# Moving vector work at the openings and group ends of a two-layer decoder step

## What was changed

The token sums of the first two hidden pairs of a layer go from VectorE to Pool, at the ends of stages 0 and 1. The blocks of these pairs are split later (all but their first blocks one stage later), and VectorE makes the first result sum of units 0 and 1 in the unit's own stage, ahead of those blocks. Where a group closes and the first output unit starts, x is added from its product 1 first. In retention's first two heads the second key part is scaled ahead of the rotations. In the last gated group the sample states' products move from the last projection to between the last two blocks of the output product.

```diff
             if not following:
-                between[5, 1], between[5, 3] = between[5, 1][1:], between[5, 3] + [state_sample]
+                between[5, 1] = between[5, 1][1:]
...
                     for k in range(2 * ns, 2 * ns + 2):
                         unit(n + k, u + k, hin, NB, ks=[block], before=mixed)
+                    if block == NB - 2:
+                        state_sample()
...
# ScalarE, feed-forward
+                if c in (1, 2):
+                    for what in ("t1", "b2", "t234"):
+                        blocks_high(2 * c - 2, what)
...
-                for j, _, _ in steps if c <= 1 else ():
-                    blocks_high(j, "b1")
-                    blocks_high(j, "t1")
                 if ahead:
                     lift(ahead, 6)
-                for j, _, _ in steps if c <= 1 else ():
-                    blocks_high(j, "b2")
-                    blocks_high(j, "t234")
+                if c <= 1:
+                    blocks_high(2 * c, "b1")
...
# VectorE, feed-forward
+                if new and new.kind == "out" and closes(old):
+                    add_half(new, 1, 0, 1)
                 if old:
-                    first_sum(old)
+                    if c > 2:
+                        first_sum(old)
                     low(old, 3)
...
                 if new:
-                    if new.kind == "out":
+                    if new.kind == "out" and not closes(old):
                         add_half(new, 1, 0, 1)
                     low(new, 2)
...
+                if c == 2:
+                    for what in ("t1", "b2", "t234"):
+                        blocks_low(2, what)
...
                 if c <= 1:
                     if old:
+                        for what in ("t1", "b2", "t234"):
+                            blocks_low(0, what)
                         last_of_sums(old)
                     low(ahead, 5)
-                    for j, _, _ in steps:
-                        for t in (1, 2, 3, 4):
-                            hidden_sum(j, t)
-                    low(new, 4)
-                    for j, _, _ in steps:
-                        blocks_low(j, "b1")
-                        blocks_low(j, "t1")
                     if old:
                         third_sum(old)
+                    first_sum(new)
+                    low(new, 4)
                     low(ahead, 6)
-                    for j, _, _ in steps:
-                        blocks_low(j, "b2")
-                        blocks_low(j, "t234")
+                    blocks_low(2 * c, "b1")
                     continue
...
# VectorE, retention: queries_keys
+            if projected:
+                scaled(rv[:, 1, :], u + 3)
             rotate_first(u, rz, rq, 1)
             rotate(u, R, rz, rq, "rot_q0", 1, 1)
             rotate_first(u, rv, rk, 3)
-            scaled(rv[:, 1, :], u + 3)
+            if not projected:
+                scaled(rv[:, 1, :], u + 3)
...
# Pool, feed-forward: the four sums of a pair, now called for c = 0 and 1
+            def hidden_sums(j):
...
+                nc.gpsimd.tensor_tensor(dst[0], src[0], src[1], ALU.subtract).then_inc(S("hsum"), 1)
+                pool.wait_ge(S("hsum"), done + 1)
+                nc.gpsimd.tensor_tensor(dst[1], src[2], dst[0], ALU.subtract).then_inc(S("hsum"), 1)
+                nc.gpsimd.tensor_tensor(dst[2], src[2], src[0], ALU.subtract).then_inc(S("hsum"), 1)
+                pool.wait_ge(S("hsum"), done + 2)
+                nc.gpsimd.tensor_tensor(dst[3], src[3], dst[1], ALU.subtract).then_inc(S("hsum"), 1)
...
                 if ahead:
                     weight_sum(ahead, 3)
+                if c <= 1:
+                    hidden_sums(2 * c)
```

More of the change, by code:

```diff
@@ L2209, in rotate, with queries_keys @@
             nc.vector.tensor_tensor(dst[:, 0, :], dst[:, 0, :], rtd[:, :], ALU.subtract).then_inc(S(done), 1)
-        def queries_keys(n, u, R, norm_steps=None):
+        def queries_keys(n, u, R, norm_steps=None, projected=False):
             tail = norm_steps or [lambda: None] * 4
@@ L2322, in retention_head @@
                          [lambda: (new_states(3, 0), new_states(3, 1), centred()), gated, normed,
-                          lambda: dve.wait_ge(S("rgate"), count("rgate", R(4, 4)))])
+                          lambda: dve.wait_ge(S("rgate"), count("rgate", R(4, 4)))], projected=not before_last)
             turned = lambda: rotate(u + 8, lambda k, per: R(k + per, per), rv, rk, "rot_k0", 2, 3)
@@ L2618, in weight_sum @@
                 nc.gpsimd.tensor_tensor(out_[:, c], in0[:, c], in1[:, c], op).then_inc(S("sum"), 1)
+            def hidden_sums(j):
+                src = [hb[:, j // 2 % 2, b, :] for b in range(4)]
+                dst = [hsum[:, b, :] for b in range(4)]
+                done = 4 * (9 * f + j // 2)
+                if j == 0:
+                    pool.wait_ge(S("unit"), u + HEAD)
+                past(pool, "hb_low", 5 * (9 * f + j // 2))
+                pool.wait_ge(S("head_gated"), HEAD // 2 * f + j + 2)
+                nc.gpsimd.tensor_tensor(dst[0], src[0], src[1], ALU.subtract).then_inc(S("hsum"), 1)
[4 more added lines that the diff above has]
+                nc.gpsimd.tensor_tensor(dst[3], src[3], dst[1], ALU.subtract).then_inc(S("hsum"), 1)
             w = units[0]
```

## The computation

```python
for i in range(DEPTH):
    x = x + 0.5 * swiglu(rmsnorm(x, norm_ffn1[i]), ffn1_w_in[i], ffn1_w_out[i])
    h = rmsnorm(x, norm_mix[i])
    m, ... = mixer_hgrn2_gla(h, ...) if i % 2 == 0 else mixer_retention(h, ...)
    x = x + m
    x = x + 0.5 * swiglu(rmsnorm(x, norm_ffn2[i]), ffn2_w_in[i], ffn2_w_out[i])
    gate = jax.nn.sigmoid(rmsnorm(x, norm_ple[i]) @ ple_w_gate[i])
    x = x + gate * (p[i] @ ple_w_proj[i])
return rmsnorm(x, norm_final), states...

def swiglu(x, w_in, w_out):
    a, b = jnp.split(x @ w_in, 2, axis=-1)
    return (jax.nn.silu(a) * b) @ w_out
```

## Baseline

| | before |
|---|---|
| time, median of 3 | 2829.83 us |
| profiled execution, its own time | 2832.15 us |
| span | 2829.0 us |
| TensorE matmul busy | 2693.5 us (95%) |
| VectorE busy | 1859.9 us (66%) |
| ScalarE busy | 1282.0 us (45%) |
| Pool busy | 1328.1 us (47%) |
| mean granted TensorE clock | 0.980 |

### Profiler output for the unedited kernel

How to read it: one execution, slowest core, us unless ns; L and a number is a source line. 1 busy time by engine, 2 the same in 40 slices (tenths; PEclk the granted TensorE clock), 3 DMA queues, 4 the chain that set the end, 5 groups by cost and what they waited for, 6 DMA issues and landing times.

```text
span 2829.0 us, 52285 instructions
## 1 busy us (share of the span) xinstructions
PE 2693.5 (95%) x19158; PEld 2553.0 (90%) x19158; DVE 1859.9 (66%) x2876; ACT 1282.0 (45%) x2311; POOL 1328.1 (47%) x1451
## 2 busy tenths in 40 slices
PE   7999999999899999998899999999999999899997
PEld 7899999898889999998899998787887789899997
DVE  7878866764547887758878864352635257878764
ACT  5565554222135566545565652222222225565552
POOL 3677743433225777613677753120302114677730
PEclk9999999999889999999999999999999999999999
DMA  3223332221022323232233223332323322223321
GB/s 129 79 88 104 95 98 72 69 69 54 32 67 69 99 88 95 86 106 68 69 102 96 90 95 141 127 105 87 117 104 132 104 89 73 86 87 105 94 98 50
DMA packets 109044, 255.71 MB, mean 90 GB/s; under 512 B 12496, under 2 KB 37216, under 8 KB 108800
## 3 DMA queue, kind: packets, MB, share of 16 engines
q1 hardware_dynamic: 96192, 206.73, 23.1%
q0 software_dynamic: 12608, 45.75, 4.4%
HBM read 227.65 MB, written 24.77 MB: 89 GB/s over the span
## 4 chain that ended last, share of the span: by engine, by line
PE 60%; DVE 8%; issue 3%; ACT 3%; POOL 1%; DVEq 0%; ACTq 0%; POOLq 0%
PE ps L997 27%; PE ps L568 13%; PE ps L590 12%; PE ps L853 1%; ACT wh L1127 1%; PE ps L917 1%; DVE ff_hidden_sums L2002 1%; PE ps L861 1%; DVE wl L1645 1%; PE ps L838 1%; ACT ps L1296 1%; DVE ff_x_low L1878 1%; PE ps L927 1%; PE ps L881 1%; PE ps L937 1%
## 5 line engine op out<-in xcount | busy, mean ns | idle before, releaser
L1899 DVE TENSOR_TENSOR wl<-ps,wh 128x512 fp32r<-128x512 f32 (+1 forms) x480 | 303.3, 632 | 147.1 <-ACT ps L1296 80.3
L1645 DVE TENSOR_TENSOR wl<-raw,wh 128x1024 fp32r<-128x1024 f32 x169 | 226.7, 1341 | 202.3 <-ACT wh L1127 201.4
L1127 ACT ACTIVATE wh<-raw 128x1024 fp32r<-128x1024 f32 x169 | 178.4, 1056 | 398.1 <-PE ps L568 204.5
L997 PE MATMUL ps<-ff_x_high,wh 128*128 128x288 f32 x1152 | 340.7, 296 | 1.4 <-DVE ff_c L1927 1.4
L997 PE MATMUL ps<-ff_x_low,wh 128*128 128x288 f32 x1152 | 341.0, 296 | 0.0
L997 PE MATMUL ps<-ff_x_high,wl 128*128 128x288 f32 x1152 | 340.1, 295 | 0.0
L590 PE MATMUL ps<-xh,wh 128*128 128x288 f32 x1248 | 298.9, 321 | 16.6 <-DVE wl L1645 11.2
L1296 ACT ACTIVATE ps<-ff_w_sums 128x512 f32<-128x512 f32 (+1 forms) x352 | 190.8, 551 | 246.5 <-POOL ff_w_sums L2618 246.1
L997 PE MATMUL ps<-ff_x_high,ff_more_high 128*128 128x288 f32 x864 | 256.2, 297 | 22.9 <-ACT ff_snap_a L1313 16.0
L590 PE MATMUL ps<-xh,wl 128*128 128x288 f32 x1248 | 271.3, 299 | 0.0
L590 PE MATMUL ps<-xl,wh 128*128 128x288 f32 x1248 | 270.1, 299 | 0.0
(11 more groups left out here) (345 smaller groups left out, 7377.8 us busy)
## 6 DMA issues: line engine op xcount, KB each, us to landing
raw<-in_w SPq DMA_DIRECT2D x169, 512.0 KB, 3.5
raw<-in_w SPq DMA_DIRECT2D x288, 256.0 KB, 2.6
raw<-in_w SPq DMA_DIRECT2D x192, 192.0 KB, 2.4
rS<-in_s_ret POOLq DMA_DIRECT2D x28, 512.0 KB, 6.8
out_ret_s<-rS POOLq DMA_DIRECT2D x28, 512.0 KB, 3.7
x<-in_xT SPq DMA_DIRECT2D x8, 288.0 KB, 6.4
out_yT<-x SPq DMA_DIRECT2D x8, 288.0 KB, 2.2
S<-in_s_hgrn POOLq DMA_DIRECT2D x4, 512.0 KB, 3.6
```

What stands on the lines that cost most here:

```text
L997: last = nc.tensor.matmul(bank(w, q), lhsT=slot(w, q, wt)[:, t], rhs=rhs, start=(k == 0 and (wt, r) == (0, 0) and q in (1, 5, 2)), stop=(k ...
L1127: nc.scalar.activation(wh[:, n.mod(2), :], raw[:, r, :], ACT.Copy).then_inc(S("hi_made"), 1)
L1645: nc.vector.tensor_tensor(wl[:, n.mod(2), :], raw[:, n.mod(NRAW), :], wh[:, n.mod(2), :], ALU.subtract)\
L1899: nc.vector.tensor_tensor(slot(w, q, 1)[:, c], src[:, c], slot(w, q, 0)[:, c], ALU.subtract)\
```

## On the chip

Change in run time: -0.17%.

| | before | after |
|---|---|---|
| time, median of 15 runs each | 2827.88 us | 2823.34 us |
| ratio after / before | | 0.9983 (95% interval 0.9976 to 0.9991) |
| profiled execution, its own time | 2832.15 us | 2823.34 us |
| its span | 2829.0 us | 2819.9 us |
| mean granted TensorE clock | 0.980 | 0.982 |

The kernel became faster by 0.17%, 4.8 us of 2828 (by the interval 2.5 to 6.8 us), against the 37 us forecast (2829.83 to 2793 us). Helper lines stand one to five lines later than before: L997 is L999, L1936 is L1937.

What follows compares the result with a forecast made beforehand. TensorE, busy for 95% of the span, was taken to bound the kernel. Terms of 24 + 4 + 8 + 2 = 38 us, less one or two for Pool slowing VectorE, gave 2793 us, range 2783 to 2808 us.

Steps and rivals of the forecast that it cites:

- The openings of the feed-forward layers: Four feed-forward openings: hidden sums on Pool and unit sums before blocks win 6 of TensorE's 7.6 idle us each, 24 us.
- strongest way to the other side: Openings: Pool's added sums delay weight sums, VectorE delivers weight lows late; 5 us lost each, about 2836 us; slower 0.04.
- Adding x first at group ends: Group ends inside the openings: TensorE's four 0.7 us waits for an add to x shrink, giving back 4 us.
- The key part scaled first in retention: Retention, two 4.7 us waits: scaling the key part before four rotations frees the bank about 4 us sooner, twice, 8 us.
- The sample states' products: Last gated group: state products that hold the norm's matmul past its squares move into a later wait, giving 2 us.

## Afterwards

### Why the prediction was wrong

The direction was right, and the time of 2823 us lies outside the range of 2783 to 2808 us: of 38 us counted, about 5 came. Term by term:

- **The openings of the feed-forward layers, 24 us forecast, 0.7 measured.** The main cause of the outcome is that the hidden sums cost more on Pool than they do on VectorE: 12.4 us over the four layers. The first half of the argument held: with the unit sums ahead of the block splits the snapshot waits (16.0 us) vanished. What failed is that the sums would be free on Pool, because Pool idles 5.72 us near where they go. Their size was right (3.3 and 3.5 us for four, against an estimate of 3 to 4), the place was not. In the kernel before, Pool's idle runs from the end of this cast, at 1370.33, to 1376.05:

```profile
1369.49 0.84 POOL L2594 CAST wh<-ff_w_sums 128x512 fp32r<-128x512 f32 x1
```

  VectorE's next low waits for that cast, and the sums were put ahead of it; VectorE, relieved of 5.1 us in the opening, idled for it 2.79 and 3.69 us. With the sums put back on VectorE and all else of the change kept, the four layers' stretches of units (from a layer's first block product to its tail) are 12.4 us shorter than in the changed kernel and the kernel takes 2810.25 us, though VectorE is then busier than in either kernel. TensorE's listed waits in the units' products fall from 36.5 to 26.5 us. Of these 3.1 us per layer the place ahead of the cast is 1.2 us (the sums put behind it on Pool gave that back); the other 1.9 stay in that second place too. Pool's later casts are then late, with VectorE idle 1.89 us for one of them; how the 1.9 us divide was not separated. The prediction had named nearly this as its strongest way to the other side (Pool's sums delay its work on the weight sums, VectorE delivers the next lows late, 5 us lost per opening) and gave a slower kernel a chance of 0.04. So the mechanism was seen and held unlikely; it came, at 3.1 us per layer.
- **A second cost, not forecast: the later splits.** The change moves the second pair's block splits into the stage in which TensorE waits for VectorE's gated product, and that product stands behind them: the wait grew from 1.3 to 5.0 us in an opening. Putting them back in the earlier stage, with the sums on VectorE too, brought the wait down to 1.2 us in the whole span and the stretches 5.4 us further down; the rest turned into waits for a snapshot and an add to x. The account of the four layers, in sums: unit sums first, with the first pair's splits later, 18.5 us won (1248.2 to 1229.7 us); the later splits of the second pair 5.4 lost; the sums on Pool 12.4 lost; 0.7 left. The parts were taken out one after the other, in one order only. Even the best of these kernels won 18.5 us here and not 24: the last 5 us of the count came in none of them.
- **Adding x first at group ends, 4 us forecast, nothing measured.** The condition asks that a unit of the output product follow directly on the unit that closes a group. Groups close with hidden tiles 5, 11, 17 and 21, but a part's output units come after tiles 6, 12 and 18, so the condition never holds and the old order stays, as the changed kernel's timeline of VectorE at a group end shows: the sum first, then x, and behind them the low.

```profile
1493.38 0.45 DVE L1928 TENSOR_TENSOR ff_c<-ps,ff_snap_z 128x288 f32<-128x288 f32 x1
1493.74 0.45 DVE L1909 SCALAR_TENSOR_TENSOR x<-ps,x 128x288 f32<-128x288 f32 x1
1494.23 0.56 DVE L1900 TENSOR_TENSOR wl<-ps,wh 128x384 fp32r<-128x384 f32 x1
```

  The eight waits of 0.7 us are all still there. The step that failed was to take the edit's text for what runs, without walking the order of units.
- **The key part scaled first in retention, 8 us forecast, nothing measured.** The bank did come free 4 us sooner (4.7 us of wait became 0.7), but the four rotations now stand ahead of the first add to x, which frees the bank of the next unit. The step that failed was to count the earlier bank as time won, without asking what frees the one after it. VectorE's and TensorE's timelines of the changed kernel:

```profile
1853.96 0.74 DVE L1656 TENSOR_TENSOR rv<-ps,rinv 128x576 f32<-128x576 f32 x1
1854.63 1.30 DVE L2202 TENSOR_TENSOR rq<-rz,cosT 128x576 f32<-128x576 f32 x1
1855.85 1.98 DVE L2209 TENSOR_TENSOR rtd<-rz,sinT 128x576 f32<-128x576 f32 x1
1857.86 1.85 DVE L2211 TENSOR_TENSOR rq<-rq,rtd 128x576 f32<-128x576 f32 x1
1859.63 0.75 DVE L2202 TENSOR_TENSOR rk<-rv,cosT 128x576 f32<-128x576 f32 x1
1860.30 0.74 DVE L1660 SCALAR_TENSOR_TENSOR x<-ps,x 128x576 f32<-128x576 f32 x1
```

```profile
1854.76 0.54 PE L568 MATMUL ps<-hid_high,wh 128*128 128x288 f32 x2 [0.69 <-DVE rv L1656]
...
1861.19 0.50 PE L568 MATMUL ps<-hid_high,wh 128*128 128x288 f32 x2 [2.99 <-DVE x L1660]
```

  A wait of 3.0 us came one unit later, and the two heads together take 323.7 us both before and after. With the rotations put one by one behind the first four adds to x the two heads take 312.1 us, and the kernel 2815.72 us.
- **The sample states' products, 2 us forecast, 2 us measured, in part by luck.** The norm's matmul starts 0.05 us behind its squares instead of 2.08, and the products fill a later wait, which is 3.8 us instead of 5.9. But the same eight products took 3.68 us in the profiled execution before and 1.98 after; an estimate from these rows is that with 1.98 us they would have held the norm before by only some 0.4 us. The rest of the 2 us goes with the lower clock of that one execution (below).

What the two profiled executions show of the change sums to 2.7 us (2.0 and 0.7), within the measured 2.5 to 6.8; as part of the 2.0 is the clock, the rest of the 4.8 us stays unexplained. The executions differ by more, 9.1 us of span. All of that lies in layer 0's mixer: from the first layer's tail to the second layer's first block product it takes 510.1 us before and 500.9 after. There the same work that the change doesn't touch took 22.56 us at a granted clock of 0.66 before (758.06 to 780.62) and 16.25 us at 1.00 after (756.62 to 772.87). Five profiled executions with the changed mixer took 499.6 to 505.1 us for this part of layer 0; of the kernel before there is one, whose own time of 2832.15 us is 4.3 us above its median. So this difference is not put down to the change.

### What to carry to other kernels

Idle time of a helper engine is room only between the right two instructions: before work is put there, look which of its next outputs the relieved engine waits for, and in which order both engines take their queues. When an operation is moved ahead to free one bank, look at what now stands behind what it jumped over: here the next bank's release became the next wait. And walk the schedule for every condition in a diff; an order that never occurs has no effect at all.

### What the runs showed of the hardware

VectorE's split of 128x864 took 1.87 us while Pool made a weight sum of 1.53 us and then a cast beside it, and 1.05 us in the run with the splits in the earlier stage, where Pool stood idle (4.72 us by its row). The moved sums do the same: a VectorE split of 128x288 took 0.73 us beside one of them in the changed kernel, and 0.45 us with the sums on VectorE and Pool idle. So work handed from VectorE to Pool is partly paid for by VectorE's own remaining operations. The Trainium skill, "Perfetto Trace Analysis", section "Optimizing Scalar/DVE Operations", warns that these two share an SBUF read port, "so offloading operations between those two might not help". The traces agree in these durations; how much of the 3.1 us that a layer's stretch lost by the sums on Pool comes from such slowing, and how much from late casts, was not separated.

```profile
1364.40 0.75 DVE L1977 TENSOR_TENSOR ff_blocks_b<-ff_hidden,ff_blocks_a 128x576 fp32r<-128x576 f32 x1
1365.07 1.05 DVE L1977 TENSOR_TENSOR ff_blocks_b<-ff_hidden_sums,ff_blocks_a 128x864 fp32r<-128x864 f32 x1
```

These are VectorE's rows of the run with the second pair's splits in stage 1. The next two are of the changed kernel and of the run with the sums on VectorE:

```profile
1359.51 0.73 DVE L1974 TENSOR_TENSOR ff_blocks_a<-ff_hidden,ff_blocks_a 128x288 fp32r<-128x288 f32 x1
...
1353.30 0.45 DVE L1974 TENSOR_TENSOR ff_blocks_a<-ff_hidden,ff_blocks_a 128x288 fp32r<-128x288 f32 x1
```

Also, a wait of 3 us in retention's projection went with a loss of 6 us. In the changed kernel TensorE did 327 instructions in the 54 us with the wait, at a granted clock of 0.94; with the rotations behind the adds and the wait gone it did 364 at 1.00. Behind the wait of 2.99 us the level fell to 1.2 GHz (granted clock 0.51 from 1861.80 to 1865.10), and once more behind a later wait of 2.27 us (0.50 from 1885.80 to 1889.10). In the other run a wait of 2.35 us stands at that later place, and the clock stayed at 1.00 behind it. Half the clock for 3.3 us, twice, is an estimated 3.3 us, about the other half of the 6; that a wait of some 2 us brought the fall in one run and not in the other is not explained here.
